# Output product of the second mixing layer in two halves of its inputs, with the convolution's norm moved beside the first half

### What does this kernel compute?

```python
def _mixer_cd(x, past, conv_prev, p):                  # x: 512 prompt and 8 sample tokens, 1024 wide
    q, k, v, f, a, gate = _split(x @ w_in, CD_SPLITS)  # 512, 512, 512, 8, 512, 512 columns
    o_c = _fox_prompt(q, k, v, logf)                   # the prompt's attention; _fox_sample for the samples,
                                                       # over 8 x 16 cached pages of keys and of values
    u = a * jax.nn.sigmoid(gate)
    y_d, conv_state = _causal_dwconv(u, conv_prev, conv_w)      # 31 taps, depthwise, 512 channels
    y_d = jax.nn.silu(_layernorm(y_d + conv_b, ln_g, ln_b))     # norm over the 512 channels
    out = jnp.concatenate([o_c.reshape(b_, l_, -1), y_d], axis=-1) @ w_out   # 1024 -> 1024
    return out, ...

# in _trunk, layer 1:
x = _layernorm(DN_ALPHA * x + out, ln_g[1, 0], ln_b[1, 0])
x = _layernorm(DN_ALPHA * x + _ffn(x, ffn_w_in[1], ffn_w_out[1]), ln_g[1, 1], ln_b[1, 1])
```

### Which lines change?

`cd_out` is computed in two halves of its inputs. The first half multiplies the four attention chunks into 8 partial tiles, which VectorE adds to the residual (scaled by ALPHA); the second multiplies the four convolution chunks into 8 more, which VectorE adds again. The weights are laid out so that one slot still serves two tiles of one half. The four sums of the convolution's norm leave the attention steps: TensorE runs one behind each of the first four tiles of the first half, and centering, squares, variance, deviation, reciprocal, scaling, Silu and the split into high and low rows follow beside the first half. The taps are spread over more steps, 6 in the even steps and 5 in the odd.

```diff
-TAPS_PER_STEP = 8
-CONV_AT = 10
+TAPS_PER_STEP = 6
...
-                                   ("cd_in", 20, 20), ("cd_out", 8, 8), ("f1_in", 44, 44), ("f1_out", 16, 8)):
+                                   ("cd_in", 20, 20), ("cd_out", 8, 16), ("f1_in", 44, 44), ("f1_out", 16, 8)):
...
+            def halves_before_ln(name, idx, inside=None):       # ScalarE
...
+                for j in range(4):
+                    next_rounded(name, 0, j, False)
+                    if inside:
+                        inside(j)
+                for j in range(4):
+                    of_tile(2 * j)
+                    if j == 3:
+                        of_tile(7)
+                    next_rounded(name, 1, j, True)
+                    if j < 3:
+                        of_tile(2 * j + 1)
...
-                if n in (CONV_AT + 1, CONV_AT + 2):
-                    conv_squares(n - CONV_AT - 1)
-                elif n == CONV_AT + 4:
-                    conv_deviation()
             turned_copy(STEPS - 1)
-            conv_out()
             act.wait_ge(y_cd, 1)
             for k in range(4):
                 split_rows(fox_hi, pj2[:, k, :], k)
-            product_before_ln("cd_out", 3)
+            def conv_norm(j):
+                if j == 0:
+                    conv_squares(0)
+                    conv_squares(1)
+                elif j == 1:
+                    conv_deviation()
+                elif j == 2:
+                    conv_out()
+            halves_before_ln("cd_out", 3, conv_norm)
...
+            def product_halves(name, split, rows, first, behind=None):       # TensorE
+                s, _, t, _ = PH[name]
+                hi, lo = rows
+                for half in range(2):
+                    for j in range(4):
+                        pe.wait_ge(w_rest, s + 4 * half + j + 1)
+                        for t2 in range(2):
+                            m = KD * half + 2 * j + t2
+                            pe.wait_ge(acc_free[t2], (t + m) // 2 + 1)
+                            out = [ps[:, 2 * t2 + h, 0:HT] for h in range(2)]
+                            for k in range(4):
+                                if j == 0 and t2 == 0:
+                                    pe.wait_ge(x_split, split + 4 * half + k + 1)
+                                mm = three(out, j % 2, 4 * (first ^ half) + k, 4 * t2 + k, hi, lo, k == 0, k == 3)
+                            mm.then_inc(slot_used if t2 else half_done, 1)
+                            if half == 0 and behind:
+                                behind(2 * j + t2)
...
-                if n in (CONV_AT, CONV_AT + 1):
-                    conv_mean(n - CONV_AT)
-                elif n in (CONV_AT + 2, CONV_AT + 3):
-                    conv_variance(n - CONV_AT - 2)
...
-            product("cd_out", split=4 * KD, rows=cd_rows, order=(4, 5, 6, 7, 0, 1, 2, 3))
+            def conv_sums(m):
+                if m < 2:
+                    conv_mean(m)
+                elif m < 4:
+                    conv_variance(m - 2)
+            product_halves("cd_out", 4 * KD, cd_rows, 0, conv_sums)
...
+            def first_half(name, m):       # VectorE
+                of_half(name, 0, m)
+                V.scalar_tensor_tensor(out=halves(x[:, m, :]), in0=halves(x[:, m, :]), scalar=ALPHA, in1=acc(m),
+                                       op0=ALU.mult, op1=ALU.add).then_inc(acc_free[m % 2], 1)
+            def second_halves(name, idx):
...
+                for m in range(KD):
+                    of_half(name, 1, m)
+                    dve.wait_ge(acc_free[m % 2], (t + KD + m) // 2 + 1)
+                    V.tensor_tensor(halves(x[:, m, :]), halves(x[:, m, :]), acc(m), ALU.add).then_inc(acc_free[m % 2], 1)
...
-                taps(TAPS_PER_STEP - 2, 4)
-                if n in (CONV_AT + 1, CONV_AT + 2):
-                    conv_center(n - CONV_AT - 1)
-                elif n in (CONV_AT + 3, CONV_AT + 4):
-                    conv_variance(n - CONV_AT - 3)
+                taps(TAPS_PER_STEP - n % 2 - 2, 4)
             mask_values(NB - 1)
-            dve.wait_ge(cv_std, 1)
-            link(V.reciprocal(rstd[:], rstd[:]))
-            for k in range(4):
-                V.tensor_tensor(pj2[:, CD_GATE + k, :], pj2[:, CD_GATE + k, :], rstd[:], ALU.mult).then_inc(cv_scaled, 1)
             keep_past(NB - 1)
             evacuate(3)
...
             for k in range(4):
                 dve.wait_ge(x_hi, 4 * KD + 1 + k)
-                V.tensor_tensor(conv_lo[:, k, :], ...
+                V.tensor_tensor(fox_lo[:, k, :], ...
+            for h in range(2):
+                first_half("cd_out", h)
+                conv_center(h)
+            for h in range(2):
+                first_half("cd_out", 2 + h)
+                conv_variance(h)
+            first_half("cd_out", 4)
+            conv_scaled()          # waits for cv_std; the reciprocal and the four products taken out above
+            for m in range(5, KD):
+                first_half("cd_out", m)
             for k in range(4):
                 dve.wait_ge(x_hi, 4 * KD + 5 + k)
-                V.tensor_tensor(fox_lo[:, k, :], ...
-            residual("cd_out", 3)
+                V.tensor_tensor(conv_lo[:, k, :], ...
+            second_halves("cd_out", 3)
```

More of the change, by code:

```diff
@@ L255, in bass_hybrid_step @@
         gate_ready = sem("gate_ready")
+        half_done = sem("half_done")
         hid_ready = sem("hid_ready")
@@ L498, in product_before_ln, with of_tile @@
                             scaled_and_rounded(name, idx, i, j)
+            def halves_before_ln(name, idx, inside=None):
+                s, _, t, _ = PH[name]
+                at = PARAM_AT["ln_gb"] + 16 * LN_OF[idx]
+                def of_tile(m):
+                    act.wait_ge(acc_free[m % 2], (t + KD + m) // 2 + 2)
+                    if m == 0:
+                        nc.scalar.activation(xh[:, :, T:TX], par[:, at:at + 16].rearrange("p (k c) -> p k c", c=2), ACT.Copy)\
+                            .then_inc(gb_hi, 1)
+                    nc.scalar.activation(xh[:, m, 0:T], x[:, m, :], ACT.Copy, scale=par[:, at + 2 * m:at + 2 * m + 1])\
+                        .then_inc(x_hi, 1)
+                for j in range(4):
[9 more added lines that the diff above has]
+                        of_tile(2 * j + 1)
             def squares(idx, part):
@@ L1064, in product @@
                     body(i)
+            def product_halves(name, split, rows, first, behind=None):
+                s, _, t, _ = PH[name]
+                hi, lo = rows
[13 more added lines that the diff above has]
+                                behind(2 * j + t2)
             def mean_sums(idx):
@@ L1561, in residual, with of_half @@
                         dve.wait_ge(acc_free[m % 2], (t + m) // 2 + 2)
+                        link(V.tensor_tensor(rstd[:], x[:, 0, :] if m == 1 else rstd[:], x[:, m, :], ALU.add))
+                        if m == KD - 2:
+                            dve.sem_inc(ln_part, 1)
+                    if m == 0:
+                        dve.wait_ge(gb_hi, LN_OF[idx] + 1)
+                        V.tensor_tensor(xl[:, :, T:TX], par[:, at:at + 16].rearrange("p (k c) -> p k c", c=2),
+                                        xh[:, :, T:TX].bitcast(F32), ALU.subtract).then_inc(gb_split, 1)
+                    dve.wait_ge(x_hi, hi + m + 1)
+                    V.scalar_tensor_tensor(out=xl[:, m, 0:T], in0=x[:, m, :], scalar=par[:, at + 2 * m:at + 2 * m + 1],
+                                           in1=xh[:, m, 0:T].bitcast(F32), op0=ALU.mult, op1=ALU.subtract).then_inc(x_split, 1)
+            def of_half(name, half, m):
+                s, _, t, _ = PH[name]
+                n = KD * half + m
+                if m % 2:
+                    dve.wait_ge(slot_used, SPLIT + s + n // 2 + 1)
+                else:
+                    dve.wait_ge(half_done, HALF_BASE[name] + n // 2 + 1)
+            def first_half(name, m):
[3 more added lines that the diff above has]
+            def second_halves(name, idx):
+                s, _, t, _ = PH[name]
+                at = PARAM_AT["ln_gb"] + 16 * LN_OF[idx]
+                hi = {0: 2, 1: 3, 3: 5}[idx] * KD
+                for m in range(KD):
+                    of_half(name, 1, m)
+                    dve.wait_ge(acc_free[m % 2], (t + KD + m) // 2 + 1)
+                    V.tensor_tensor(halves(x[:, m, :]), halves(x[:, m, :]), acc(m), ALU.add).then_inc(acc_free[m % 2], 1)
+                    if 0 < m < KD - 1:
+                        dve.wait_ge(acc_free[m % 2], (t + KD + m) // 2 + 2)
                         link(V.tensor_tensor(rstd[:], x[:, 0, :] if m == 1 else rstd[:], x[:, m, :], ALU.add))
@@ L2153, in conv_variance, with conv_scaled @@
                 V.tensor_scalar(rstd[:, cols(h)], ps[:, 6, 0:HT], 1.0 / 512, None, ALU.mult).then_inc(cv_taken, 1)
+            def conv_scaled():
+                dve.wait_ge(cv_std, 1)
+                link(V.reciprocal(rstd[:], rstd[:]))
+                for k in range(4):
```

(15 more changed lines are left out.)

### What does the profiler show before the change?

One profiled execution on the slowest core, in us unless ns is written; L12 is line 12 of the kernel. 1 busy time (PEld: TensorE's weight loads), 2 busy tenths in 40 slices (PEclk: granted clock), 3 DMA queues, 4 the chain that ended last, 5 costly groups with the idle time before them and its releaser, 6 DMA issues.

```text
span 1449.9 us, 29472 instructions
## 1 busy us (share of the span) xinstructions
PE 1371.7 (95%) x11694; PEld 1286.2 (89%) x11694; DVE 813.2 (56%) x995; ACT 451.5 (31%) x597; POOL 582.7 (40%) x256
## 2 busy tenths in 40 slices
PE   7999978999999999999899998898989999999994
PEld 7999947999999999999899973458989999999994
DVE  2263665677765444222856999836587655550045
ACT  3332213233333222222432233443343332232123
POOL 2333301436556655433322323002445556663451
PEclk9999968999999999999999999998999999999997
DMA  6222201223232333221678998882222332232211
GB/s 236 71 77 74 88 15 35 88 73 92 76 117 63 116 98 114 86 94 58 196 258 274 302 321 291 279 286 108 88 73 87 89 97 89 87 114 100 80 41 59
DMA packets 84431, 180.82 MB, mean 125 GB/s; under 512 B 25977, under 2 KB 25978, under 8 KB 83842
## 3 DMA queue, kind: packets, MB, share of 16 engines
q1 hardware_dynamic: 83666, 175.82, 37.4%
q0 software_dynamic: 688, 3.92, 0.7%
HBM read 173.66 MB, written 6.05 MB: 124 GB/s over the span
## 4 chain that ended last, share of the span: by engine, by line
PE 79%; DVE 8%; SPq 5%; issue 3%; ACT 2%; DMA 1%; POOL 1%; ACTq 0%; DVEq 0%; POOLq 0%
PE ps L986 71%; SPq L373 3%; SPq L366 2%; PE ps L1297 2%; DVE pj L2028 1%; PE ps L1180 1%; PE ps L1113 1%; DVE sq L1589 1%; POOL wl L831 1%; DVE sq L1587 1%; PE ps L1268 1%; DMA raw<-in_w_ab_in 0%; DVE rstd L1594 0%; ACT sq L504 0%; PE ps L1250 0%
## 5 line engine op out<-in xcount | busy, mean ns | idle before, releaser
L831 POOL TENSOR_TENSOR wl<-raw,wh 128x1024 fp32r<-128x1024 f32 (+1 forms) x179 | 493.4, 2757 | 613.7 <-ACT wh L426 613.7
L986 PE MATMUL ps<-xh,wh 128*128 128x260 f32 x2112 | 437.1, 288 | 17.9 <-DVE xl L1638 9.9
L986 PE MATMUL ps<-xl,wh 128*128 128x260 f32 x2112 | 431.6, 286 | 0.0
L986 PE MATMUL ps<-xh,wl 128*128 128x260 f32 x2112 | 431.1, 286 | 0.0
L426 ACT ACTIVATE wh<-raw 128x1024 fp32r<-128x1024 f32 (+1 forms) x179 | 200.2, 1118 | 596.8 <-PE ps L986 596.2
L986 PEld LDWEIGHTS ps<-xh,wh 128*128 128x128 f32 x2112 | 332.8, 192 | 23.1 <-issue 19.9
L986 PEld LDWEIGHTS ps<-xl,wh 128*128 128x128 f32 x2112 | 332.1, 191 | 0.0
L986 PEld LDWEIGHTS ps<-xh,wl 128*128 128x128 f32 x2112 | 331.2, 191 | 0.0
L986 PE MATMUL ps<-hh,wh 128*128 128x260 f32 x704 | 142.2, 283 | 0.0
L986 PE MATMUL ps<-hh,wl 128*128 128x260 f32 x704 | 141.7, 282 | 0.0
L986 PE MATMUL ps<-hl,wh 128*128 128x260 f32 x704 | 141.4, 282 | 0.0
(11 more groups left out here) (341 smaller groups left out, 1557.1 us busy)
## 6 DMA issues: line engine op xcount, KB each, us to landing
raw<-in_w_f_in SPq DMA_DIRECT2D x88, 512.0 KB, 3.6
pages<-in_cache_kt SPq DMA_DIRECT2D x128, 256.0 KB, 4.2
pages<-in_cache_v SPq DMA_DIRECT2D x128, 256.0 KB, 4.1
raw<-in_w_f_out SPq DMA_DIRECT2D x32, 704.0 KB, 4.0
raw<-in_w_ab_in SPq DMA_DIRECT2D x23, 512.0 KB, 3.5
raw<-in_w_cd_in SPq DMA_DIRECT2D x20, 512.0 KB, 3.6
raw<-in_w_ab_out SPq DMA_DIRECT2D x8, 512.0 KB, 3.4
raw<-in_w_cd_out SPq DMA_DIRECT2D x8, 512.0 KB, 6.2
```

Of the source, the lines that this page charges most:

```text
L831: nc.gpsimd.tensor_tensor(wl[:, j % SPLIT, 0:b * P], raw[:, j, 0:b * P], wh[:, j % SPLIT, 0:b * P].bitcast(F32), ALU.subtract).then_inc(w_ ...
L986: mm = nc.tensor.matmul(out[h], w[:, slot, block_at * P:block_at * P + P], rows[k][:, HT * h:end if h else HT], start=start and a, stop=st ...
```

### How long did it take before?

| what | value |
| --- | --- |
| median of 3 runs | 1453.45 us (1450.46 to 1453.61) |
| profiled execution | 1451.8 us |
| span of its trace | 1449.9 us |
| TensorE busy | 1371.7 us, 95% of the span |
| VectorE busy | 813.2 us, 56% |
| ScalarE busy | 451.5 us, 31% |
| GpSimd busy | 582.7 us, 40% |
| mean granted TensorE clock | 0.968 |

### What happened to the run time?

Change in run time: +0.99%.

The changed kernel took 1466.09 us (median of 4 runs, 1465.04 to 1467.16), the kernel before 1452.17 us beside it (1450.46 to 1453.61): a ratio of 1.0099, with a 95% interval from 1.0086 to 1.0113. That is 13.9 us slower. The forecast of "slower" holds; its 1460.4 us is 5.7 us too low, and the time lies above the stated range, which ended at 1463.5 us.

What follows compares the result with a forecast made beforehand. Bound by the value-page queue in the attention steps and by TensorE in `cd_out`: 8.1 + 1.4 + 1.3 - 3.3 = plus 7.5 us, less half a microsecond for a freer page stream, giving 1460.4 us, range 1456.0 to 1463.5.

Steps and rivals of the forecast that it cites:

- The forecast of "slower": Whole kernel: slower by over 0.2%, chance 0.86; within 0.2% 0.07, faster by over 0.2% 0.07.
- The norm sums: Four sums of 2.02 us each, hidden in the attention steps before, now between cd_out's tiles on TensorE: plus 8.1 us.
- The hand-over: From attention to cd_out: without reciprocal and scaling ahead of the last copies, cd_out starts 3.3 us earlier.
- The wait before tile 7: First half of cd_out: VectorE does reciprocal and scaling (5.9 us) before freeing tile 5's banks; TensorE waits some 1.4 us.
- The clock: In cd_out: as many matmuls as before, no clock loss counted behind the two new waits.
- second wait: Between cd_out's halves: TensorE waits for the last partial tile's addition and the first low convolution rows, another 1.3 us.
- The page stream: Attention steps: the queue issuing value pages hardly waits, so fewer taps bring almost nothing; half a microsecond taken off.
- The strongest rival that the prediction named: Early steps: pages wait for TensorE and VectorE; stream ends some 8 us earlier, clock holds (2 us), about 1450 us; chance unstated.

### Why the prediction had the side right and the time wrong

**The main cause.** The second mixing layer's output product is a stretch that TensorE bounds, and the change put the convolution's norm into it. `cd_out` and the first weight slot of `f1_in` took 54.52 us before and 73.71 us after, 19.2 us more: 7.0 us for the four norm sums, 3.66 us of waiting before tile 7, 3.25 us of waiting between the halves, and 5.3 us that are left, most of them matmuls at the lower clock behind those waits. The attention steps, the hand-over to the product and the rest of the program give 4.4 us back, which leaves the 14.8 us of the span. With the product in halves but the whole norm and the taps where they had been, the kernel took 1453.76 us, 1.0008 of the kernel before (0.9992 to 1.0024): the halving itself is free.

**The norm sums: right, 1.1 us too dear.** The prediction said that they hide behind the page transfers in the attention steps and cost 8.1 us between the tiles of the product. They took 4 times 1.75 us there, 7.0 us. With the sums and eight taps back in the steps the stretch was 6.7 us shorter; in the steps no cost of them shows, for with the same taps these took 110.18, 112.30 and 113.06 us with the sums and 111.70 us without.

**The hand-over: right in kind.** It said that `cd_out` follows the last pages 3.3 us sooner once the reciprocal and the scaling are gone from ahead of it. The distance, from the last group of matmuls on value pages to the first of `cd_out`, fell from 10.54 to 7.99 us, by 2.6 us. The 3.5 us forecast from the end of the value sum to `cd_out` were 3.65 us; most of what is missing is that the last group ran for 1.68 us and not for 1.07, most of it at a granted clock of 0.50. In three traces of the changed kernel with one edit that group took 1.06 or 1.07 us, and the distance was 7.4 us.

**The wait before tile 7: its size failed.** The partial tiles go into two pairs of banks in turn, so tile 7 needs the pair that tile 5 filled. The prediction said that VectorE does reciprocal and scaling, 5.9 us, before it frees tile 5's banks, and that TensorE waits 1.4 us. The order was right, but the four products took 4.70 us instead of 2.53, because GpSimd's operation on a weight slot runs beside them: one product took 2.86 us and the others 0.69. TensorE waited 3.66 us. With GpSimd's operations cut to 16 columns for the two weight slots that it takes beside the products and the low rows, the products took 2.55 us and TensorE waited 1.51 us, the forecast size. The same happened between the halves, where TensorE needs the low rows of the convolution: 1.3 us forecast, 3.25 us measured. The first 1.49 us of it, for the first low row, are of the forecast size; the other 1.76 us are the second low row, which took 2.88 us beside GpSimd. With the short operation the four took 2.58 us and not 4.72, and 1.49 us of waiting was left.

The Trainium skill, page "SBUF — State Buffer", section "Who interferes with whom", says that a VectorE instruction with two inputs in SBUF contends with a GpSimd instruction that reads SBUF, that the ports they share are an exclusive lock, and that the order of issue decides which one blocks. This case's traces agree. The first product, 0.05 us ahead of GpSimd's operation, kept its 0.70 us, and GpSimd's took 2.87 us instead of 2.39. The second product, which came while GpSimd's operation ran, took 2.86 us; the other two took 0.69 us each.

The forecast took the 2.53 us from a stretch in which GpSimd had only issued transfers. The trace of the kernel before showed the price some 20 us on, in VectorE's timeline, beside a GpSimd operation at 1001.44:

```profile
998.05 0.75 DVE L1570 SCALAR_TENSOR_TENSOR xl<-x,par,xh 128x520 fp32r<-128x520 f32 x1
...
1002.09 2.39 DVE L1570 SCALAR_TENSOR_TENSOR xl<-x,par,xh 128x520 fp32r<-128x520 f32 x1 [0.42 <-ACT xh L485]
```

**The clock: a term that was missing.** The prediction said that the matmuls of the product are as many as before, and priced them alike. It knew that a wait can cost clock, for it put 2 us on the clock at the hand-over, but it gave its own two new waits none. Behind them the matmuls ran at a granted clock of 0.50: tile 7 took 5.43 us and not 2.87, and the next 24 matmuls, behind the second wait, took 5.4 us and not 2.9. That is 5.1 us; the start of `cd_out`, slow in both kernels, gave back 0.7. The other 0.9 of the 5.3 us are spread over the remaining matmuls and stay unexplained. With tile 5's addition moved ahead of the products, the first wait and its slow tile were both gone, the stretch was 6.6 us shorter, and the kernel took 1458.07 us. With GpSimd's two operations cut short the clock did not fall behind either wait, and the stretch was 8.3 us shorter.

The Trainium skill, page "TensorE: Matmul & The Clock Gate", section "What's actually happening", says that the engine's clock has two levels and that an idle stretch takes it to the lower one. The traces agree: 0.50 after the wait of 3.66 us, 1.00 after that of 1.51 us. They also show 0.50 behind waits of 1.49 and 1.76 us with 0.96 us of matmuls between them.

**The page stream: half right.** The prediction said that the queue of page transfers paces the steps with hardly a wait, so fewer taps bring almost nothing; it put 0.5 us on this. In the pair of traces the steps gained 1.2 us. But the changed kernel with eight taps per step took 111.70 us for them against 107.60 us for the change beside it, 4.1 us more, all of it up to the sixth group of matmuls on value pages. The wait that costs it stood in the trace of the kernel before, in TensorE's timeline:

```profile
882.59 1.51 PE L1388 MATMUL ps<-con,prob 128*128 128x128 f32 x6 [3.84 <-ACT prob_t L774]
```

It is 0.24 us in the changed kernel's trace. The steps behind it took 91.4 us in that one trace of the kernel before and 93.5 to 95.0 us in the seven other traces; that hid the gain, and why it was so stays open. The strongest rival that the prediction named, a stream that waits for TensorE and VectorE in the early steps, was right in kind; but it gave 8 us for it where 4.1 were measured, and the clock was still at 0.50 at the start of `cd_out`.

**The sum.** Forecast, in the order sums, first wait, second wait, hand-over, steps: 8.1 + 1.4 + 1.3 - 3.3 - 0.5 = 7.0 us. Measured in the traces, with 5.3 us for clock and remainder behind the waits: 7.0 + 3.7 + 3.2 + 5.3 - 2.6 - 1.2 = 15.4 us, less 0.6 us outside these stretches, 14.8 us. The side was no luck, as the sums and the two waits carry it; the number failed by the length of the two waits (4.2 us) and by the clock.

### What carries over to other kernels?

Work that is moved beside a stretch bound by TensorE is free only if none of it runs on TensorE and nothing TensorE needs queues behind it; put the addition that frees a bank ahead of the long operations (one such move was worth 6.6 us here). Take the price of a VectorE operation from rows in which GpSimd is as busy as it will be in the new place, and reckon with slow matmuls behind each new wait of TensorE (2.6 us of loss behind one of 3.66 us here, none behind one of 1.51 us). When steps seem paced by transfers, look at the first of them alone: a queue that hardly waits in one trace may hide 4 us that another engine costs at the start.

### What did the runs show of the hardware?

- A wait of 1.51 us between matmuls left the granted clock at 1.00, and the 24 matmuls behind it took 3.1 us; one of 3.66 us was followed by some 5 us at 0.50. Two waits of 1.49 and 1.76 us with 0.96 us of matmuls between them were also followed by 5 us at 0.50, and a single one of 2.79 us by 0.9 us at 1.00 and 3.3 us at 0.50. In the changed kernel the slow matmuls cost 2.6 us behind the first wait and 2.5 us behind the second, where the waits themselves were 3.66 and 3.25 us.
- A VectorE operation of 0.69 us with both inputs in SBUF takes 2.86 us when it meets GpSimd's operation of 2.4 us; the price is paid once for each GpSimd operation and not for each of VectorE's. If VectorE's comes first, GpSimd's pays: 2.87 us instead of 2.39. Four VectorE operations with one input in PSUM took 1.44 us beside a GpSimd operation and 1.43 us without one.
- Runs of one and the same kernel before spread from 1445.95 to 1454.78 us here, so differences under some 3 us between two kernels need the ratio's interval and not two single runs.
